# One of eight input tiles begins 32 bytes further into its row

### What does this kernel compute?

```python
def modulate(x, gain, shift, scale):
    return rms_norm(x, gain) * (1.0 + scale[:, None]) + shift[:, None]

def swiglu(h, w1, w3, w2):
    return (jax.nn.silu(h @ w1) * (h @ w3)) @ w2
...
        h = modulate(x, norm_ffn1[l], sh1, sc1)
        x = x + 0.5 * (1.0 + g1)[:, None] * swiglu(h, ffn1_w1[l], ffn1_w3[l], ffn1_w2[l])
        h = modulate(x, norm_mix[l], sh2, sc2)
        y = token_mix(h, cos, sin, w_in[l], ...)
        x = x + (1.0 + g2)[:, None] * y
        h = modulate(x, norm_ffn2[l], sh3, sc3)
        x = x + 0.5 * (1.0 + g3)[:, None] * swiglu(h, ffn2_w1[l], ffn2_w3[l], ffn2_w2[l])
```

### Which lines change?

The last of the eight tiles of `h` (high and low) starts 8 elements, 32 bytes, further into its row, together with its four shift columns. All reads and writes go through a small class that adds the lead; the two vector instructions that write the shift columns of all eight tiles become four, two for the first seven tiles and two for the last.

```diff
+LEAD = 8
+FIRST_LED = 7
...
+class Tiles:
+    def __init__(self, rows, width):
+        self.rows, self.width = rows, width
+
+    def __getitem__(self, at):
+        lead = LEAD if at[1] >= FIRST_LED else 0
+        return self.rows[at[0], at[1], lead : lead + self.width]
...
-        self.h_hi = self.fold_hi[:, :, 0:T]
-        self.h_lo = self.fold_lo[:, :, 0:T]
+        self.h_hi = Tiles(self.fold_hi, T)
+        self.h_lo = Tiles(self.fold_lo, T)
+        self.folded_hi = Tiles(self.fold_hi, TW)
+        self.folded_lo = Tiles(self.fold_lo, TW)
...
-        v.tensor_scalar(p.fold_hi[:, :, T:TW], shift, 1.0, None, ALU.mult).then_inc(p.sem["mod_prep"], 1)
+        plain, led = slice(0, FIRST_LED), slice(FIRST_LED, KD)
+        near, far = slice(T, TW), slice(LEAD + T, LEAD + TW)
+        v.tensor_scalar(p.fold_hi[:, plain, near], shift[:, plain], 1.0, None, ALU.mult)
+        v.tensor_scalar(p.fold_hi[:, led, far], shift[:, led], 1.0, None, ALU.mult).then_inc(p.sem["mod_prep"], 1)
         dve.wait_ge(p.sem["mod_prep"], prep + st.n_vec + 1)
-        v.tensor_tensor(p.fold_lo[:, :, T:TW], shift, p.fold_hi[:, :, T:TW].bitcast(F32), ALU.subtract).then_inc(
+        v.tensor_tensor(p.fold_lo[:, plain, near], shift[:, plain], p.fold_hi[:, plain, near].bitcast(F32), ALU.subtract)
+        v.tensor_tensor(p.fold_lo[:, led, far], shift[:, led], p.fold_hi[:, led, far].bitcast(F32), ALU.subtract).then_inc(
             p.sem["mod_prep"], 1)
...
+    hi, lo = (p.folded_hi, p.folded_lo) if width == TW else (p.h_hi, p.h_lo)
...
-            ins = three_pass(p, out, (s + b) % SLOTS, k, p.fold_hi[:, k, 0:width], p.fold_lo[:, k, 0:width],
+            ins = three_pass(p, out, (s + b) % SLOTS, k, hi[:, k], lo[:, k],
```

### Where does the old version spend its time?

The page is one execution under the profiler, slowest core; times in us unless marked ns, Lnnn a source line. Parts: engine busy times, 40 slices in busy tenths (PEclk is TensorE's granted clock), DMA queues, the critical chain, the costliest instruction groups (busy, mean ns, idle before and its releaser), DMA issues.

```text
span 2901.5 us, 62065 instructions
## 1 busy us (share of the span) xinstructions
PE 2777.6 (96%) x24636; PEld 2694.8 (93%) x24636; DVE 2288.7 (79%) x3726; ACT 1499.5 (52%) x2555; POOL 450.0 (16%) x487
## 2 busy tenths in 40 slices
PE   5999989999999998999999999999999999999998
PEld 5999878999999998789999998899987999999998
DVE  7998766679978786666898988888877889777654
ACT  3435655564454475554545446544776644544642
POOL 0015012010110210200104011202046101102102
PEclk9999999999999999999999999999999999999999
DMA  8996403459968652135797884488421589676353
GB/s 337 350 360 207 153 17 117 137 181 337 365 229 289 232 177 81 60 111 188 272 350 256 317 322 156 157 329 328 162 95 59 189 304 344 216 274 211 137 183 130
DMA packets 173162, 632.28 MB, mean 218 GB/s; under 512 B 19216, under 2 KB 19600, under 8 KB 172560
## 3 DMA queue, kind: packets, MB, share of 16 engines
q1 hardware_dynamic: 124128, 450.82, 43.9%
q10 hardware_dynamic: 48816, 178.41, 17.4%
HBM read 628.10 MB, written 1.05 MB: 217 GB/s over the span
## 4 chain that ended last, share of the span: by engine, by line
PE 82%; DVE 9%; ACT 5%; issue 2%; DMA 1%; POOL 0%; ACTq 0%; DVEq 0%; SPq 0%; POOLq 0%
PE psum L608 24%; PE psum L609 24%; PE psum L610 23%; DVE w_lo L578 3%; DVE qkv L1449 1%; ACT w_hi L566 1%; DVE xl L2731 1%; DMA raw<-stream_dram 1%; PE psum L2829 1%; PE psum L2849 1%; PE psum L1830 1%; ACT h_hi L1105 1%; PE psum L2843 1%; ACT sm L2326 1%; PE psum L624 1%
## 5 line engine op out<-in xcount | busy, mean ns | idle before, releaser
L608 PE MATMUL psum<-h_hi,w_hi 128*128 128x256 f32 (+1 forms) x4464 | 1258.4, 282 | 4.8 <-DVE w_lo L578 1.9
L609 PE MATMUL psum<-h_hi,w_lo 128*128 128x256 f32 (+1 forms) x4464 | 1250.8, 280 | 0.0
L610 PE MATMUL psum<-h_lo,w_hi 128*128 128x256 f32 (+1 forms) x4464 | 1248.7, 280 | 0.0
L578 DVE TENSOR_TENSOR w_lo<-raw,w_hi 128x1024 fp32r<-128x1024 f32 x852 | 1071.8, 1262 | 158.3 <-ACT w_hi L566 157.2
L566 ACT ACTIVATE w_hi<-raw 128x1024 fp32r<-128x1024 f32 x852 | 877.3, 1055 | 371.9 <-DMA raw<-stream_dram 177.2
L608 PEld LDWEIGHTS psum<-h_hi,w_hi 128*128 128x128 f32 x4464 | 842.6, 189 | 14.3 <-DVE h_lo L1205 6.1
L609 PEld LDWEIGHTS psum<-h_hi,w_lo 128*128 128x128 f32 x4464 | 841.5, 189 | 0.8 <-issue 0.7
L610 PEld LDWEIGHTS psum<-h_lo,w_hi 128*128 128x128 f32 x4464 | 840.3, 188 | 0.0
L608 PE MATMUL psum<-u_hi,w_hi 128*128 128x256 f32 x1584 | 443.0, 280 | 2.4 <-ACT length L1162 2.4
L609 PE MATMUL psum<-u_hi,w_lo 128*128 128x256 f32 x1584 | 443.4, 280 | 0.0
L610 PE MATMUL psum<-u_lo,w_hi 128*128 128x256 f32 x1584 | 442.4, 279 | 0.0
(11 more groups left out here) (456 smaller groups left out, 3561.8 us busy)
## 6 DMA issues: line engine op xcount, KB each, us to landing
raw<-stream_dram SPq DMA_DIRECT2D x852, 512.0 KB, 4.2
ada_w<-ada_dram ACTq DMA_DIRECT2D x328, 512.0 KB, 5.5
tmp<-c_dram ACTq DMA_DIRECT2D x8, 512.0 KB, 4.3
x<-x_dram SPq DMA_DIRECT2D x1, 1024.0 KB, 10.4
ctx_x<-ctx_dram ACTq DMA_DIRECT2D x1, 1024.0 KB, 4.8
means<-means_dram ACTq DMA_DIRECT2D x1, 1024.0 KB, 6.8
out_dram<-tmp SPq DMA_DIRECT2D x4, 256.0 KB, 2.5
const<-const_dram SPq DMA_DIRECT2D x1, 785.0 KB, 13.4
```

The lines of the kernel that those rows point to most:

```text
L578: p.nc.vector.tensor_tensor(p.w_lo[:, slot].rearrange("p k m -> p (k m)"), p.raw[:, slot], p.w_hi[:, slot].rearrange("p k m -> p (k m)").b ...
L608: mm(out, p.w_hi[:, slot, k], hi, start=start, stop=False, skip_group_check=skip)
L609: mm(out, p.w_lo[:, slot, k], hi, start=False, stop=False, skip_group_check=skip)
L610: return mm(out, p.w_hi[:, slot, k], lo, start=False, stop=stop, skip_group_check=skip)
```

### What were the times without the change?

| | |
|---|---|
| median of 3 runs | 2904.61 us (2884.21 to 2907.83) |
| profiled execution | 2903.26 us, span 2901.5 us, mean granted clock 0.984 |
| PE (matmul) busy | 2777.6 us, 96% of the span, 24,636 instructions |
| PEld (weight load) busy | 2694.8 us, 93% |
| DVE, ACT, POOL busy | 79%, 52%, 16% |
| chain that ended last | PE 82%, DVE 9%, ACT 5%; lines 608, 609 and 610 (the three passes) 24%, 24%, 23% |
| matmuls on `h` in `three_pass` | 3 x 4464 |
| matmuls on `u` in `three_pass` | 3 x 1584 |
| DMA | mean 218 GB/s |

### What was expected?

TensorE was taken to bound the kernel; seven feed-forward stages turning fast would save 50 us, 2905 to 2855 us, other stages perhaps some 20 us more, no new locking nothing. Forecast 2857 us, within 2815 to 2915 us.

### What happened to the run time?

Run time stayed within half a per cent, up by 0.31%.

The change made the kernel slightly slower: 2911.25 us (median of 20 runs, 2903.37 to 2915.76) against 2904.49 us (20 runs, 2884.21 to 2911.00), ratio 1.0031, 95% interval 1.0017 to 1.0045 (taken over all runs, not as the ratio of the two medians), so 4.9 to 13.1 us. The spread says more than the median.

What follows compares the result with a forecast made beforehand.

Steps and rivals of the forecast that it cites:

- sentence on the other side: Slower, chance 0.16 beyond 1%: all 13,392 normed-input matmuls slow, 60 us; or both fast feed-forward stages lost, 14 us.
- the two fast stages: Two of nine feed-forward stages, already fast before the change, 1584 matmuls each; losing just them: 14 us, giving 2919 us.

### Why was the prediction right or wrong?

The direction was wrong: 2857 us was forecast, 50 us faster, and the kernel became 6.8 us slower (2904.49 to 2911.25 us). That the measured time lies inside the stated range (2815 to 2915 us) is no merit of the mechanism: the range reached past the case in which nothing changes.

What held: the change adds nothing noticeable by itself on the other engines (with the split vector instructions alone, and no tile shifted, the ratio is 1.0010, interval 0.9989 to 1.0032), what it acts on is the spacing of the matmuls, and that spacing has two paces, 113.3 and 117.8 ns from start to start, which hold for whole stages. (The 24 steps read for the fast pace run from a matmul on `h` to one on `u`; both parts have 113.3 ns.)

The step that failed is that a different address once in eight tiles would set the pace anew to the fast one in seven more feed-forward stages, 7 x 1584 x 4.5 ns = 50 us. Nothing in the rows showed which way it would be set; I took the better of two. In the profiled run of the changed kernel all nine stages are slow, 118.1 ns on `h` and 117.8 ns on `u`, and none of the 50 us came:

- **The main cause is that the fast pace ends at a tile that lies elsewhere within 256 bytes.** Take unbroken rows of at least 15 fast steps (111 to 115 ns) on `h`. With the last tile 32, 64 or 128 bytes off the traces have 36 of them; 34 end at the first matmul of that tile, the other two at a wait before it, and the longest has 22 steps. In the kernel before, with the split alone and with the tile 256 bytes off there are 58; none ends there, and the longest have 917, 166 and 313 steps. In time: with the tile 64 bytes off, where its matmuls cost nothing more in the slow pace, the kernel took 2907.21 us, against 2897.95 us with the split alone on the same chip. What the pace is worth depends on how many fast stages the kernel would have had: with the tile 128 bytes off, on another chip, the loss was 4.4 us (2907.64 against 2903.25 us, ratio 1.0012, interval 0.9998 to 1.0025), not clear of noise. With 256 bytes off the time was that of before (ratio 1.0005, interval 0.9990 to 1.0021).
- **The shifted tile also costs a little by itself.** 32 bytes off, a matmul takes 2.2 ns more on average, 6.7 ns for the three of a tile. That is seen in the time of a unit (24 matmuls, eight tiles) at the slow pace: 2.827 us in place, 2.833 with one tile shifted, 2.853 with four, 2.880 with eight. With 558 units on `h` (4464 / 8) one tile makes 3.7 us. The times agree roughly: four and eight shifted tiles took 11.7 and 22.5 us more than one tile 64 bytes off on the same chip, 2.9 and 2.8 us a tile.

By this estimate 3.7 of the 6.8 us are the tile's own cost and some 3 us the end of the fast rows. No run separates the two on that chip, and with an interval of 4.9 to 13.1 us for the whole loss it stays open which of them is larger there.

The prediction's sentence on the other side named both, but sized them wrongly. Losing the two fast stages was put at 14 us, two stages of 1584 matmuls. The fast rows of the kernel before hold 1445 steps in each (917 on `h`, 528 on `u`), so 2 x 1445 x 4.45 ns = 12.9 us. The same matmul in either trace, ahead of and behind each of the two stages, shows it; before:

```profile
641.49 0.28 PE L609 MATMUL psum<-h_hi,w_lo 128*128 128x256 f32 x1
...
824.22 0.28 PE L609 MATMUL psum<-h_hi,w_lo 128*128 128x256 f32 x1
...
1397.65 0.28 PE L609 MATMUL psum<-h_hi,w_lo 128*128 128x256 f32 x1
...
1580.38 0.28 PE L609 MATMUL psum<-h_hi,w_lo 128*128 128x256 f32 x1
```

and after:

```profile
641.50 0.28 PE L624 MATMUL psum<-h_hi,w_lo 128*128 128x256 f32 x1
...
830.92 0.28 PE L624 MATMUL psum<-h_hi,w_lo 128*128 128x256 f32 x1
...
1401.96 0.28 PE L624 MATMUL psum<-h_hi,w_lo 128*128 128x256 f32 x1
...
1591.37 0.28 PE L624 MATMUL psum<-h_hi,w_lo 128*128 128x256 f32 x1
```

The changed kernel falls behind by 6.7 us in each, 13.4 us together, the shifted tile's cost in these stages included. With that cost in all other units the two profiled runs should lie 16.6 us apart. The spans show 9.8 (2901.5 to 2911.3 us); the rest came back elsewhere. One part was traced, in the stage around 1700 us. The windows are the same stretch of its work in either kernel (length, busy (matmuls), granted clock, DMA share, GB/s), with the matmul that ends a wait there; before:

```profile
1697.00:1711.00 14.00, 11.64 (x87) 0.88 0.95 361
1707.79 0.58 PE L608 MATMUL psum<-u_hi,w_hi 128*128 128x256 f32 x1 [2.36 <-ACT length L1162]
```

and after:

```profile
1708.00:1722.00 14.00, 13.18 (x112) 1.00 0.99 379
1717.50 0.38 PE L623 MATMUL psum<-u_hi,w_hi 128*128 128x256 f32 x1 [0.82 <-ACT length L1182]
```

In the run before TensorE sat idle for 2.36 us instead of 0.82, and after that its matmuls started 0.21 us apart up to 1710.9 us; a granted clock of 0.88 is a part of the stretch at 1.2 GHz instead of 2.4. Together that is 87 matmuls against 112, some 3 us, about half of it the longer wait. Why the wait differed, and what else came back, was not traced. Two single runs are no measure of the median either: the kernel before has runs from 2884 to 2911 us, and how many fast stages each of them had is not shown, since only one was profiled.

That the shift would add a whole step to all 13,392 matmuls on `h`, 60 us, was the other half of that sentence. The true price is half such a step, and only on the eighth of them that is shifted.

On the size of the paces: the Trainium skill ("TensorE: Matmul & The Clock Gate", section "Wait — 56ns, not 53.3ns?") gives a start-to-start distance of N / 2.4 GHz plus about 2.5 ns for back-to-back matmuls at the full clock, measured at 128 and 512 columns; by that formula 256 columns would take about 109 ns, an estimate. This case's traces, with a new weight tile for each matmul, show 113.3 and 117.8 ns and never that figure in these stages; for this kernel the measurement decides.

### What carries over to other kernels?

Where TensorE is busy without a gap, read the distance between starts, not the mean duration: one number for each stage shows whether a kernel runs at one pace or at several, and what the better one would be worth. Leave the tiles of the moving operand at one place within 256 bytes: here a single tile 32 bytes off paid twice, with its own cost and with the end of the fast pace, and moving all eight tiles by 32 bytes cost more (1.2%). A pace that is found in some stages or runs and not in others is no gain that a disturbance will hand out; here the shifted tile only took it away. And where a kernel has such a pace, one profiled run before and one after do not show what a change did to it: look for the place at which the pace ends, over many rows.

### What did the runs show of the hardware?

- Back-to-back matmuls of 256 fp32r columns, each with its own weights, ran at 113.3 or at 117.8 ns from start to start, at a granted clock of 1.00 in both. Mostly the pace is taken up when TensorE starts again after a wait or after matmuls of another kind, and then kept, for up to 1445 steps; what decides it at the start stayed open. In one stage of the run with all eight tiles 32 bytes off it changed without either, from 120.0 ns on `h` to 113.3 ns on `u`.
- The fast pace went on over tiles 1024 and 1536 bytes apart and over one shifted by 256 bytes, and ended at tiles shifted by 32, 64 and 128 bytes (34 of 36 rows of 15 steps or more; the other two had ended at a wait before that tile). With all eight tiles of `h` 32 bytes off no row of eight fast steps appeared on `h`.
- A moving operand 32 bytes off its place, which was a multiple of 64 bytes, cost 2.2 ns a matmul, in proportion to the number of such tiles (6.7, 26.6 and 53.3 ns a unit for one, four and eight); 64, 128 and 256 bytes cost nothing in the slow pace, and 128 bytes took off 0.3 ns a matmul on `h` in six of nine stages (117.5 against 117.8 ns).
